# Modulation tiles, column sums and low-rank products reordered in the first stage of a decoder trunk

**Trace summary.** How to read it: one execution, slowest core, us unless ns; L and a number is a source line. 1 busy time by engine, 2 the same in 40 slices (tenths; PEclk the granted TensorE clock), 3 DMA queues, 4 the chain that set the end, 5 groups by cost and what they waited for, 6 DMA issues and landing times. The chain is left out here.

```text
span 3324.3 us, 57085 instructions
## 1 busy us (share of the span) xinstructions
PE 3206.4 (96%) x21428; PEld 2750.0 (83%) x21428; DVE 2601.7 (78%) x4810; ACT 1161.7 (35%) x1786; POOL 2054.3 (62%) x1303
## 2 busy tenths in 40 slices
PE   8998998899999999999999988999999999999998
PEld 3444887699999999888888766999999998888886
DVE  8582664489998886598898764899988866998897
ACT  0112454233334443333333422333344433333333
POOL 1221445267776555888888702777855567888884
PEclk9996999999999999999999999999999999999999
DMA  8860002268877897999999623677878989999995
GB/s 310 300 208 27 4 4 77 107 236 274 274 257 237 317 328 269 386 349 347 355 354 343 237 83 113 247 266 257 280 239 307 325 287 379 349 341 364 348 344 178
DMA packets 364075, 856.31 MB, mean 258 GB/s; under 512 B 32969, under 2 KB 201393, under 8 KB 355538
## 3 DMA queue, kind: packets, MB, share of 16 engines
q1 hardware_dynamic: 278610, 542.98, 47.0%
q0 software_dynamic: 85248, 310.42, 26.2%
HBM read 750.46 MB, written 102.81 MB: 257 GB/s over the span
## 5 line engine op out<-in xcount | busy, mean ns | idle before, releaser
L1775 PE MATMUL peer_acc<-peer_hhi,peer_uhi 128*128 128x384 f32 x2048 | 696.8, 340 | 8.7 <-POOL peer0same_ulo L1975 4.3
L1775 PE MATMUL peer_acc<-peer_hlo,peer_uhi 128*128 128x384 f32 x2048 | 685.9, 335 | 0.0
L1975 POOL TENSOR_TENSOR peer1same_ulo<-peer_u,peer_uhi 128x1024 fp32r<-128x1024 f32 x128 | 311.8, 2438 | 191.5 <-ACT peer_uhi L1855 190.0
L1975 POOL TENSOR_TENSOR peer0same_ulo<-peer_u,peer_uhi 128x1024 fp32r<-128x1024 f32 x128 | 311.6, 2437 | 191.4 <-ACT peer_uhi L1855 190.6
L1775 PEld LDWEIGHTS peer_acc<-peer_hhi,peer_uhi 128*128 128x128 f32 x2048 | 386.0, 188 | 12.3 <-POOL peer0same_ulo L1975 5.6
L1851 ACT ACTIVATE peer_gel<-peer_acc 128x384 f32<-128x384 f32 x256 | 125.9, 492 | 765.6 <-PE peer_acc L1775 764.9
L1775 PEld LDWEIGHTS peer_acc<-peer_hlo,peer_uhi 128*128 128x128 f32 x2048 | 386.0, 188 | 1.0 <-issue 0.5
L2006 POOL TENSOR_TENSOR peer1lsame_vlo<-peer1l_v,peer1l_vhi 128x1024 fp32r<-128x1024 f32 x128 | 311.2, 2432 | 84.4 <-ACT peer1l_vhi L1890 83.8
L2006 POOL TENSOR_TENSOR peer0lsame_vlo<-peer0l_v,peer0l_vhi 128x1024 fp32r<-128x1024 f32 x128 | 311.6, 2434 | 83.4 <-ACT peer0l_vhi L1890 82.8
L2038 DVE SCALAR_TENSOR_TENSOR peer_acc<-peer_row,peer_p_g,peer_acc 128x1024 f32<-128x1024 f32 x254 | 325.3, 1281 | 36.0 <-DMA peer_row<-in_pe_v,peer_idx 36.0
L1775 PE MATMUL peer_acc<-peer_hhi,peer0same_ulo 128*128 128x384 f32 x1024 | 343.6, 336 | 0.0
(11 more groups left out here) (446 smaller groups left out, 6908.0 us busy)
## 6 DMA issues: line engine op xcount, KB each, us to landing
peer_u<-in_pe_uT SPq DMA_DIRECT2D x256, 512.0 KB, 6.2
peer0l_v<-in_pe_v SPq DMA_DIRECT2D x128, 512.0 KB, 6.0
peer1l_v<-in_pe_v SPq DMA_DIRECT2D x128, 512.0 KB, 5.8
activations<-peer_gel SPq DMA_DIRECT2D x256, 192.0 KB, 6.3
rw_g<-in_ada POOLq DMA_DIRECT2D x80, 512.0 KB, 5.2
routing<-peer0m_wb SPq DMA_DIRECT2D x24, 1024.0 KB, 8.9
peer0l_wt<-routing SPq DMA_DIRECT2D x64, 384.0 KB, 7.4
peer0l_gl<-activations SPq DMA_DIRECT2D x128, 192.0 KB, 7.1
```

The source lines that it names most:

```text
L1775: mm = pe.matmul(ub[e % 2][:, 0:SD], a, h[:, k, 0:SD], start=(n == 0), stop=(n == 3 * KT - 1))
L1975: g.tensor_tensor(ulo[:, q].rearrange("p k e -> p (k e)"), u[:, q].rearrange("p k e -> p (k e)"), uhi[:, e % NH].bitcast(F32).rearrange("p ...
```

**Timings so far.**

| what | before |
|---|---|
| median time of 3 runs | 3327.49 us (3324.11 to 3330.13) |
| the profiled execution: own time, span in the trace | 3326.24 us, 3324.3 us |
| PE (TensorE) busy, share of the span | 3206.4 us, 96% |
| DVE (VectorE) busy | 2601.7 us, 78% |
| ACT (ScalarE) busy | 1161.7 us, 35% |
| POOL (GpSimd) busy | 2054.3 us, 62% |
| DMA `rw_g<-in_ada`, 80 of 512 KB, issue to landing | 5.2 us (median) |

**Computes.**

```python
cond = jax.nn.silu(c)                                   # c: (1, 1024)
mod = (cond @ ada_w[i] + ada_b[i])                      # i = 0, 1; six rows of 1024 each
h = x * (1 + scale1) + shift1                           # x: (512, 1024)
xx = jnp.pad(h, ((0, 0), (1, 0), (0, 0)))[:, :-1] - h
xs = h[None] + xx[None] * mu[:, None, None, :]          # six inputs
r, k, v = jnp.einsum('nbsd,nde->nbse', xs[:3], w_rkv)   # 1024 x 1024 each
w = -jax.nn.softplus(-(w0 + jnp.tanh(xs[3] @ w1) @ w2)) - 0.5   # low rank 64
a = jax.nn.sigmoid(a0 + (xs[4] @ a1) @ a2)                      # low rank 64
g = jax.nn.sigmoid(xs[5] @ g1) @ g2                             # low rank 160 = 128 + 32
...
```

**Patch.** The ring of modulation tiles gets four more tiles, in `rw["v"]`, for the first 40 of the 80 tiles; from tile 40 on it is the four of `rw["g"]` again, and ScalarE writes `v` only when tile 39 has been used. VectorE now makes three modulations behind input 3 and one behind input 4 (two and two before). On TensorE the sums 6, 7 and 8 move: 6 from between the last two V products to the last step over `k` of the first six, 7 from behind the `w2` products to the place ahead of the last two V products, 8 from ahead of the first gates to the place between the two `g1` products. The `a1` product moves behind the first four gates, sum 9 stands behind it, the other four gates follow, and the eight `a2` products come last, with the transpose of the modulations in their middle instead of at the end.

```diff
@@ -174,8 +174,9 @@
         first_w = [rw[n][:].rearrange("p k s -> p (k s)")[:, 2 * D * b:2 * D * b + 2 * D].rearrange("p (m k q) -> p m k q", m=2, q=P)
                    for n in ("kT", "aT") for b in range(2)]
         first_acc = [sq[:, b, 0:2 * P].rearrange("p (m q) -> p m q", q=P) for b in range(2)]
-        mod_w = rw["g"]
-        NM = mod_w.shape[1]
+        NG, NV = TT, 5 * KT
+        mod_w = [rw[n][:, t] for n in ("g", "v") for t in range(NG)]
+        NM = len(mod_w)
         mod_sum = [mod_acc[:], rw["aT"][:].rearrange("p k s -> p (k s)")[:, 0:D]]
         raw_rows = sq[0:modT.shape[1], 0, 0:P]
         w2, a2, g2a, g2b = w[0][0:DL + 1, :], w[1][0:AL, :], w[2], w[3][0:GR, :]
@@ -202,16 +203,22 @@
         V6 = TW + 1
         S0 = V6 + KT - RING
         TG = S0 + 2 * TT
-        TA = TG + 2
-        GA = TA + 1
-        A0 = GA + TT
-        GB = A0 + KT
-        END = GB + TT
+        GA = TG + 2
+        TA = GA + TT
+        GB = TA + 1
+        A0 = GB + TT
+        END = A0 + KT
         xs_order = (0, 1, 2, 3, 5, 4)
         slot_of = {0: 0, 1: 1, 2: 0, 3: 1, 5: 1, 4: 0}
         free_after = {2: K0, 3: V0, 5: TW + 1, 4: S0}
-        mods_after = {1: 2, 2: 4, 3: 2, 4: 2}
+        mods_after = {1: 2, 2: 4, 3: 3, 4: 1}
         assert sum(mods_after.values()) == BESIDE_PRODUCTS
+
+        def mod_at(n):
+
+            if n < NV:
+                return n % NM, 16 * (n // NM + 1)
+            return n % NG, 16 * (NV // NM + (n - NV) // NG + 1)
 
         def w_at(n, k):
             at = KT * n + k
@@ -268,9 +275,10 @@
         def _(pool):
             pool.wait_ge(first_step, KT * 6)
             for n in range(BESIDE_PRODUCTS * KT):
-                if n >= NM:
-                    pool.wait_ge(mod_used, n - NM + 1)
-                pool.dma_start(mod_w[:, n % NM], ada[FIRST_MODS + n // KT, n % KT]).then_inc(mod_loaded[n % NM], 16)
+                ahead, slot = NM if n < NV else NG, mod_at(n)[0]
+                if n >= ahead:
+                    pool.wait_ge(mod_used, n - ahead + 1)
+                pool.dma_start(mod_w[slot], ada[FIRST_MODS + n // KT, n % KT]).then_inc(mod_loaded[slot], 16)
 
         @block.vector
         def _(dve):
@@ -326,14 +334,15 @@
 
             def add_mod(n):
                 k, acc = n % KT, mod_sum[n // KT % 2]
-                dve.wait_ge(mod_loaded[n % NM], 16 * (n // NM + 1))
+                slot, loaded = mod_at(n)
+                dve.wait_ge(mod_loaded[slot], loaded)
                 if k == 0:
                     if n >= 2 * KT:
                         dve.wait_ge(mod_summed, n // KT - 1)
-                    v.tensor_scalar(acc, mod_w[:, n % NM], cond[:, 0:1], None, ALU.mult).then_inc(mod_used, 1)
+                    v.tensor_scalar(acc, mod_w[slot], cond[:, 0:1], None, ALU.mult).then_inc(mod_used, 1)
                 else:
                     dve.wait_ge(mod_used, n)
-                    v.scalar_tensor_tensor(out=acc, in0=mod_w[:, n % NM], scalar=cond[:, k:k + 1], in1=acc, op0=ALU.mult,
+                    v.scalar_tensor_tensor(out=acc, in0=mod_w[slot], scalar=cond[:, k:k + 1], in1=acc, op0=ALU.mult,
                                            op1=ALU.add).then_inc(mod_used, 1)
 
             sum_first(0)
@@ -449,7 +458,7 @@
                 step(0, k)
             rest(0, 6)
             rest(0, 7)
-            sums_in = {(1, 3): 0, (1, 6): 1, (2, 1): 3, (2, 4): 4, (2, 6): 5}
+            sums_in = {(1, 3): 0, (1, 6): 1, (2, 1): 3, (2, 4): 4, (2, 6): 5, (2, 7): 6}
             for k in range(KT):
                 if (1, k) in sums_in:
                     sum_mod(sums_in[1, k])
@@ -474,8 +483,8 @@
             pe.wait_ge(lora_loaded, 48)
             pe.wait_ge(xs_made, 4 * KT)
             product(DL, [(w1[:, k], xs[:, slot_of[3], k]) for k in range(KT)])
+            sum_mod(7)
             rest(2, 6)
-            sum_mod(6)
             rest(2, 7)
             assert count[0] == S0
             pe.wait_ge(low_loaded, 16 * 5)
@@ -484,12 +493,10 @@
             for half in range(2):
                 for t in range(TT):
                     product(P, [(tw[:, t * P:(t + 1) * P], w2[:, half * HALF:(half + 1) * HALF])])
-            sum_mod(7)
             pe.wait_ge(xs_made, 5 * KT)
             product(P, [(g1[:, k, 0:P], xs[:, slot_of[5], k]) for k in range(KT)])
+            sum_mod(8)
             product(GR, [(g1[:, k, P:GL], xs[:, slot_of[5], k]) for k in range(KT)])
-            pe.wait_ge(xs_made, 6 * KT)
-            product(AL, [(a1[:, k], xs[:, slot_of[4], k]) for k in range(KT)])
 
             def gates(half):
                 for t in range(TT):
@@ -497,16 +504,18 @@
                     product(P, [(tg[:, 0, t * P:(t + 1) * P], g2a[:, cs]), (tg[0:GR, 1, t * P:(t + 1) * P], g2b[:, cs])])
 
             pe.wait_ge(evacuated, TG + 2)
-            sum_mod(8)
             gates(0)
+            pe.wait_ge(xs_made, 6 * KT)
+            product(AL, [(a1[:, k], xs[:, slot_of[4], k]) for k in range(KT)])
             sum_mod(9)
+            gates(1)
             pe.wait_ge(evacuated, TA + 1)
             for m in range(KT):
+                if m == KT // 2:
+                    pe.wait_ge(raw_made, 1)
+                    pe.transpose(mod_bank[0:modT.shape[1], 0:P], raw[:], const["ident"][:]).then_inc(raw_turned, 1)
                 product(P, [(a2[:, m * P:(m + 1) * P], ta[:])])
-            gates(1)
             assert count[0] == END
-            pe.wait_ge(raw_made, 1)
-            pe.transpose(mod_bank[0:modT.shape[1], 0:P], raw[:], const["ident"][:]).then_inc(raw_turned, 1)
 
         @block.scalar
         def _(act):
@@ -534,6 +543,7 @@
                 nc.scalar.activation(sq[:, m % 2], ring[(K0 + m) % RING], ACT.Square,
                                      scale=cols[:, 64 + m:65 + m]).then_inc(sq_made, 1)
                 take(K0 + m, rw["kT"][:, m], ACT.Copy)
+            act.wait_ge(mod_used, NV)
             for j in range(RING):
                 take_v(j)
             take(TW, tw[0:DL], ACT.Tanh, DL)
@@ -546,13 +556,13 @@
                     take(S0 + half * TT + t, rw["s"][:, t, half * HALF:(half + 1) * HALF], ACT.Sigmoid)
             take(TG, tg[:, 0], ACT.Sigmoid)
             take(TG + 1, tg[0:GR, 1], ACT.Sigmoid, GR)
-            take(TA, ta[:], ACT.Copy, AL)
             act.wait_ge(mod_used, BESIDE_PRODUCTS * KT)
             take_gates(0)
+            take(TA, ta[:], ACT.Copy, AL)
+            take_gates(1)
             act.wait_ge(mod_summed, BESIDE_PRODUCTS)
             for m in range(KT):
                 take(A0 + m, rw["aT"][:, m], ACT.Sigmoid, bias=cols[:, 56 + m:57 + m])
-            take_gates(1)
 
 
 def spread(cols, n):
```

**After the run.** The edit hardly moved the run time (-0.17%).

The changed kernel took 3323.39 us (median of 20 executions, 3308.60 to 3331.85), the kernel before 3328.48 us (median of 20, 3324.11 to 3331.11). The ratio is 0.9983, with a 95% interval of 0.9975 to 0.9990: faster by 0.17%, about 5 us, and not by the 14 that were forecast. The spread is as telling as the median.

| mean clock of the execution | executions | mean time | lowest to highest |
|---|---|---|---|
| 0.984 to 0.987 | 7 | 3314.0 us | 3308.60 to 3320.47 us |
| 0.980 to 0.982 | 13 | 3326.2 us | 3322.96 to 3331.85 us |

What follows compares the result with a forecast made beforehand. TensorE was taken to bound the stage's end: 14.3 us from the tail, 3 near 224 us and 2 from the transpose made 19; less waits and a possible clock fall, about 14 net, so 3314 us, between 3308 and 3328.

Steps and rivals of the forecast that it cites:

- The first stage is bound by TensorE, and what is taken off its end carries through: End of the first stage: TensorE's rows stand back to back, every microsecond taken off carries through to later stages.
- Full clock in the tail is worth 14.3 us: Last four gates and eight a2 products: held at full clock they give back 7.6 + 6.7 = 14.3 us.
- The likeliest case is that the tail holds full clock: Last gates and a2 products: the clock stays full, net gain about 14 us; faster was given 0.68.
- the strongest way to no gain: Sum 9 before 32-row gates: clock falls at gates(1), stays down through a2, 14.3 us lost; same 0.22, slower 0.10.
- The dip behind the `w2` products costs 3 us: Near 224 us: half clock costs 3 us, estimated from some 6 us of work at double length.
- The early transpose hides 2 us: Before the next stage: the early transpose hides the modulation rows' store, 2 of the 2.86 us of wait.
- TensorE waits about 2 us at sum 6, and the clock may fall once there: Sum 6, at about 187.2 us: TensorE waits about 2 us for VectorE; a clock fall may cost some 2 more.
- A new wait of 0.7 us ahead of the first gates: First gates: they now wait for ScalarE's tg, a cost of 0.7 us.
- The time of the unfavourable case, 3330 us: Whole kernel: with all 14.3 us lost and the wait at sum 6 unshortened, 3330 us, slower than the kernel before.

Runs made afterwards that it cites:

- the second timing of the changed kernel: The changed kernel itself, nothing altered, timed again on another chip beside the kernel before: 3325.06 us (median of 9), 0.9977 of the kernel before.

**Why the prediction was wrong.**

The prediction was 3314 us; the median is 3323.39 us, against 3328.48 before. Most of its terms came out near their size. What failed is the largest of them, 14.3 us for a tail of the stage (the last four gates and the `a2` products) that is held at full clock: in the profiled execution the tail gave back 1.0 us.

**The main cause of the measured outcome.** The change was to win back some 14 us by keeping TensorE at full clock (2.4 GHz, granted clock 1.00) in the last products of the first stage. In most executions it didn't. In both profiles of the changed kernel the clock fell to half (1.2 GHz, 0.50) in the last four gate products, 1 to 2 us behind the one-column sum of the last modulation (sum 9), and stayed there to the end of the stage: gates and `a2` products took 14.20 + 14.38 = 28.6 us in one and 14.90 + 14.38 = 29.3 us in the other, against 16.09 + 13.51 = 29.6 us in the kernel before. That 19 of 29 executions lost it is inferred from their mean clocks. These form two groups, of 0.980 to 0.982 and of 0.984 to 0.987, whose means are 0.0045 apart; some 28 us at half clock lower the mean of 3320 us by 0.0042, an estimate from the profiles. The 19 average 3326.1 us, 2 us below the kernel before, and the 10 in which the mean clock stayed up average 3314.8 us. The median lies in the slower group.

Moving that sum alone gives the tail back. With it in the middle of the `a1` product, whose products contract over 128 rows, and nothing else altered, the kernel took 3312.88 us (0.9955 of the kernel before, 0.9942 to 0.9968). Its profile has gates and `a2` at full clock, 8.50 + 7.40 us, and the mean clock stayed up in five executions of five; a second kernel with the same edit did so in five more. At the share of the changed kernel, 10 of 29, ten in a row would have a chance of about 1 in 40,000. So the few rows of gates and `a2` don't lose the clock by themselves.

That the sum alone doesn't either is less firmly shown. With the sum left in place but the 32-row halves of the last gates turned into 128-row products (which computes something else), the clock stayed at 1.00 in the profile and all five executions took 3313.21 to 3315.92 us; five in a row have a chance of about 1 in 200 at 10 of 29. But the kernel with only sums 6 and 7 moved back, which has the sum ahead of the 32-row gates too and was timed in the same turns as these variants, stayed up in four executions of six. At that share five in a row have a chance of about 1 in 8, and ten in a row of about 1 in 60.

What the runs bear out best is that the clock is at risk where a one-column sum stands next to products of few rows, and is lost there in some executions and not in others. Two places in the profile of the kernel before set limits to this. Sum 8 stood directly ahead of the first four gates, and these took 8.48 us at full clock; only behind the next sum, ahead of the 64-row products, did the clock fall. And the sum behind the 65-row `w2` products saw the clock fall while it ran itself, with 128-row products still to come, so few rows ahead of a sum seem to count too; among the sums of that profile with 128-row products on both sides none saw the clock fall. Sums 8 and 9, and two windows of the same execution (granted clock 0.56 within the sum behind `w2`, and 0.58 behind sum 9):

```profile
248.04 1.95 PE L389 MATMUL rwp_ps<-const_made,rwp_mod_acc 128*128 128x1 f32 x16
...
258.25 1.95 PE L389 MATMUL rwp_ps<-const_made,rw_aT 128*128 128x1 f32 x16
```

```profile
223.00:224.00 1.00, 1.00 (x7) 1.00 (x7) 1.00 (x3) 0.13 (x1) 0.00 (x0) 0.56 0.00 0
...
260.00:264.00 4.00, 4.00 (x7) 1.71 (x7) 1.22 (x6) 1.26 (x2) 0.00 (x0) 0.58 0.00 2
```

**Point by point.**

- *The first stage is bound by TensorE, and what is taken off its end carries through.* Right. With the last sum moved into `a1` the next stage started 16.5 us earlier (278.21 against 294.70 us), and the kernel was 15.7 us shorter.
- *Full clock in the tail is worth 14.3 us.* Right in size where it is had: with the last sum moved the gates took 8.50 us and `a2` 7.40, 15.9 against 29.6 us before, or 13.7 us.
- *The likeliest case is that the tail holds full clock.* Wrong, and this is the step that failed. The prediction named the other case as the strongest way to no gain (the clock falls at the start of the last gates and stays down through `a2`), which is what both profiles show, but left only 0.32 for no gain or a loss; by the mean clocks it came in 19 of 29. The profile before held the warning: there too the last sum stood between gates and 64-row products, and the clock fell just behind it. The change put 128-row products (`a1`) ahead of that sum, but behind it only exchanged 64-row products for gates, few rows for few rows. The same profile also held a sign for the other case, the first four gates that kept the clock right behind a sum.
- *The dip behind the `w2` products costs 3 us.* Right. With 128-row products directly behind `w2` the window at 228 us is at 1.00, and the three `g1` and `a1` products take 7.03 + 7.05 + 7.08 = 21.2 us, where they took 24.0 in the kernel before.
- *The early transpose hides 2 us.* It hid 1.4: 4.7 us passed between the transpose and the next stage's first product (290.04 to 294.70 us), and 3.3 now pass between the last product and it.
- *TensorE waits about 2 us at sum 6, and the clock may fall once there.* Right: the wait was 1.05 to 2.12 us in the four profiles that have it, and in two of them (behind 2.12 and 1.05 us, and not behind 1.60 and 1.10) the clock fell, for another 3.3 us (in the profile of the changed kernel 1.2 in the sum and 2.1 in the step behind it). With sums 6 and 7 moved back neither is seen; together with the last sum in `a1` that gave 3309.53 us.
- *A new wait of 0.7 us ahead of the first gates.* Right, 0.68 us.
- *The time of the unfavourable case, 3330 us.* Too high by 4 us. It took the wait at sum 6 as unshortened, at some 4.5 us; the longer ring brought that modulation forward by 2.4 us, and the dip behind the wait doesn't come in every execution (one of the two profiles of the changed kernel has none).

In the execution that lost only the tail, the profile of the second timing of the changed kernel, the first stage adds up: 2.9 us from the dip behind `w2`, 0.5 from the sum that stood in it (2.31 us before, 1.84 at full clock), 1.4 from the transpose and 0.3 in the tail, less 1.1 of wait at sum 6, 0.7 ahead of the gates and 0.3 by which it was already behind at 182 us, is 3.0 us; its next stage started 2.9 us earlier (291.84 against 294.70). Its 3326.79 us stand against a median of 3329.74 us of the kernel before in the same turns.

**Why some executions lose the clock and some don't** wasn't shown directly; both profiles of the changed kernel are of executions that lost it. The Trainium skill, in "TensorE: Matmul & The Clock Gate", section "What's actually happening", says that the activity window of the clock gate is free-running and doesn't reset when a kernel starts. By that rule the same order of work can fall on either side from one execution to the next; the two groups, 10 and 19 of 29, agree with it, but no run here shows the phase of that window. The Trainium skill, in the section "HAM oscillation — how this bites in real kernels" of the same page, describes a clock that is lost in waits for a DMA. The dip at sum 6 is akin to that in that it came behind a wait, here for VectorE; but the clock fell behind a wait of 1.05 us in one profile and held behind one of 1.60 us in another, so the length of the wait doesn't decide it here. The fall behind the last sum is not of that kind: TensorE's rows stand back to back there, so a wait isn't needed.

**What to carry to other kernels.**

Where a profile shows the granted clock at half in a stretch where TensorE never waits, look at what the products are, not only at whether they follow each other. A one-column sum between products of 128 rows on both sides kept the clock in ten executions of ten here; next to products that contract over few rows it is worth a trial elsewhere. Before pricing such a reorder, check each sum's two new neighbours: with few rows behind the last sum, the gain of some 14 us came in a third of the executions instead of in all. And when identical executions spread more than those of the kernel before (23 us against 7 here), sort them by their mean clock before reading the median.

**What the runs showed of the hardware that was not expected.**

- At full clock the four gates took 8.50 us with their products of 128 and 32 rows in turn, and 7.11 us with 128 rows in all of them, in the same number of products. The 32-row products saved nothing, and the four gates were 1.4 us longer with them. Whether the change of row count from product to product costs that isn't shown apart, as the 128-row variant also takes the same operands twice; eight products of 65 rows each, without such a change (`w2`), took 7.03 us.
- Once lost, the clock came back in 7 us or less under 128-row products (in the changed kernel's profile it was at half at 192 to 196 us and at 0.92 on average over the next 4 us), but not in 27 to 29 us of gates and 64-row products (before and changed), though TensorE didn't wait once in them. In these profiles, whether a stretch of few rows cost double depended on the state in which it was entered: the 64-row products took 3.70 us for four in all four profiles in which the clock had not fallen in the gates ahead of them (three of these with the 32-row halves), and 7.19 us in the two of the changed kernel.
